# A hybrid encoder block: x and mem read already turned, and the first chunk of the cross-attention keys computed ahead of x

## The diff under test

The host lays out x and mem turned as well (x_turned, mem_turned), the parameter vectors as one [128, 75] array (rows), and router_b and the lam vectors already repeated over the partitions. The turned mem, the rows and then kv0's weights are read first; x, and x turned, come behind them. kv0 becomes the first chunk of ORDER and of TensorE's program: it runs on mem multiplied by its gain only (VectorE takes the even slices, ScalarE the odd), and VectorE multiplies its result by mem's norm factors later. For x, ScalarE sums the squares of the first 128 tokens and VectorE those of the second; the factors go on the diagonal of a matrix, which a product with ones spreads over all partitions, and VectorE scales the turned x, slice by slice, in place. mem's factors are made in the same way behind in3, and memT and kv0's result are scaled by them. Hunks that only name buffers or pass an argument on are left out.

```diff
--- before.py
+++ after.py
@@ -76,7 +76,7 @@
 
 
 PRE_CHUNKS = {}
-for _w, _m, _ns in (("in", "w_in", (2, 3, 6, 0, 1, 4, 5, 7, 8, 9, 10, 11, 12)), ("kv", "wkv_x", (0, 1, 2, 3, 4, 5)),
+for _w, _m, _ns in (("kv", "wkv_x", (0,)), ("in", "w_in", (2, 3, 6, 0, 1, 4, 5, 7, 8, 9, 10, 11, 12)), ("kv", "wkv_x", (1, 2, 3, 4, 5)),
                     ("out", "w_out", range(4)), ("kv", "wkv_x", (6,)), ("wq", "wq_x", range(4)), ("kv", "wkv_x", (7,)),
                     ("wo", "wo_x", range(4))):
     for _n in _ns:
@@ -249,13 +248,11 @@
         def chunk(label, bank=None):
             place(label, ORDER.index(label) % 2 if bank is None else bank)
 
-        for n in range(4):
-            place(f"xT{n}", 2 + n)
-        place("prm", 6)
+        chunk("kv0")
+        place("x_factors", 2)
         chunk("in2")
         chunk("in3")
-        for n in range(4):
-            place(f"memT{n}", 2 + n)
+        place("mem_factors", 3)
         chunk("in6")
         chunk("in0")
         place("ksum", 6)
@@ -386,20 +382,13 @@
             r = ROW[name] + n0
             return prm[:, r:r + n].unsqueeze(2).to_broadcast([P, n, P])
 
-        def rows_dma(eng, rows):
-            for name, n in rows:
-                src = a[name]
-                src = src[0].rearrange("h n -> (h n)") if name == "r_k" else src[0]
-                eng.dma_start(prow[ROW[name]:ROW[name] + n, :], src.rearrange("(r p) -> r p", p=P)).then_inc(sem("rows_in"), 16)
-
         block = ctx.enter_context(nc.Block())
 
 
         @block.sync
         def _(sp):
-            for i in range(NT):
-                sp.dma_start(h[:, i, :], a["x"][0, i * P:(i + 1) * P, :]).then_inc(sem(f"x{i}_in"), 16)
-            rows_dma(sp, ROWS[7:])
+            sp.dma_start(memT.rearrange("p k t -> p (k t)"), a["mem_turned"]).then_inc(sem("memT_in"), 16)
+            sp.dma_start(prm[:, :], a["rows"]).then_inc(sem("rows_in"), 16)
 
             w1v, w2v = a["moe_w1"], a["moe_w2"]
 
@@ -429,16 +418,19 @@
                 if n >= PRE:
                     product(sp, ORDER[n - PRE])
                 sp.dma_start(ring[:, n % PRE, :], a[w][part]).then_inc(landed[n % PRE], 16)
-                if n == 1:
+                if n == 0:
+                    for i in range(NT):
+                        sp.dma_start(h[:, i, :], a["x"][0, i * P:(i + 1) * P, :]).then_inc(sem(f"x{i}_in"), 16)
+                    sp.dma_start(xT.rearrange("p k t -> p (k t)"), a["x_turned"]).then_inc(sem("xT_in"), 16)
+                if n == 2:
                     sp.dma_start(memN[:, :, :], a["mem"][0].rearrange("(i p) d -> p i d", p=P)).then_inc(sem("mem_in"), 16)
                 if n == 2:
                     sp.dma_start(lora[0:64, :], a["w2"][0]).then_inc(sem("lora_in"), 16)
                     sp.dma_start(lora[64:128, :], a["a2"][0]).then_inc(sem("lora_in"), 16)
                     sp.dma_start(g2s[:, :], a["g2"][0]).then_inc(sem("lora_in"), 16)
                     sp.dma_start(rws[:, :, :], a["router_w"][0].rearrange("(k p) e -> p k e", p=P)).then_inc(sem("router_in"), 16)
-                    sp.dma_start(rbs[:, :], a["router_b"].to_broadcast([P, E])).then_inc(sem("router_in"), 16)
-                    for m, name in enumerate(("lam_q1", "lam_k1", "lam_q2", "lam_k2")):
-                        sp.dma_start(lamv[:, m, :], a[name].to_broadcast([P, HD])).then_inc(sem("lam_in"), 16)
+                    sp.dma_start(rbs[:, :], a["router_b"]).then_inc(sem("router_in"), 16)
+                    sp.dma_start(lamv.rearrange("p m k -> p (m k)"), a["lam_rows"]).then_inc(sem("lam_in"), 16)
                 if n >= ORDER.index("out0") + PRE and early:
                     if n == ORDER.index("out0") + PRE:
                         sp.wait_ge(sem("mixers_through"), 1)
@@ -586,18 +576,22 @@
 
             act.wait_ge(sem("ones_ready"), 1)
             link(s.activation(st[:, 63:64], ones[:, 0:1], ACT.Square))
-            for i in range(NT):
-                act.wait_ge(sem(f"x{i}_in"), 16)
-                link(s.activation(squares[:, :], h[:, i, :], ACT.Square, accum_out=st[:, 2 + i:3 + i]))
-                act.sem_inc(sem("x_stat_ready"), 1)
-            act.wait_ge(sem("mem_in"), 16)
-            sumsq(memN, 0)
-
+            act.wait_ge(sem("rows_in"), 16)
+            act.wait_ge(sem("memT_in"), 16)
+            for k in range(1, KC, 2):
+                r = ROW["mem_norm_g"] + k
+                s.activation(memT[:, k, :], memT[:, k, :], ACT.Copy, scale=prm[:, r:r + 1]).then_inc(sem("mem_gained_odd"), 1)
+            act.wait_ge(sem("x0_in"), 16)
+            s.activation(squares[:, :], h[:, 0, :], ACT.Square, accum_out=st[:, 2:3]).then_inc(sem("x_stat_ready"), 1)
+            act.wait_ge(sem("x_stat_ready"), 1)
             def copy(dst, name, view=None):
                 src = product(act, name)
                 drain(s.activation(dst, view(src) if view else src, ACT.Copy), name)
 
             two = lambda v: v.rearrange("p (a b) -> p a b", a=2)
+            copy(kmT[:, 0:2, :], "kv0", two)
+            act.wait_ge(sem("mem_in"), 16)
+            sumsq(memN, 0)
 
             def unshifted(m):
 
@@ -670,7 +664,6 @@
             for j in range(P // SUB):
                 act.dma_start(XTb[SUB * j:SUB * j + SUB, :, :, SUB * j:SUB * j + SUB].rearrange("c i h a -> c (i h) a"),
                               blocks[1, j].rearrange("q c a -> c q a")).then_inc(sem("XT_in"), 16)
-            copy(kmT[:, 0:2, :], "kv0", two)
             for i in range(NT):
                 copy(Zr[:, i, :, HD:P], f"MV{i}", lambda v: v.rearrange("p (h k) -> p h k", h=NH))
             four = lambda v: v.rearrange("p (h k) -> p h k", h=4)
@@ -823,12 +816,14 @@
                 pe.wait_ge(landed[n % PRE], 16 * (n // PRE + 1))
                 return ring[:, n % PRE, :].rearrange("p (k n) -> p k n", k=KC)
 
-            def turned_parts(label, src):
+            def turned_parts(label, src, before=lambda k: None):
 
                 w = weights(label)
                 o = begin(pe, label)
                 for q in range(2):
                     for k in range(KC):
+                        if q == 0:
+                            before(k)
                         ins = t.matmul(o[:, q * T:(q + 1) * T], w[:, k, q * P:(q + 1) * P], src[:, k, :],
                                        start=(k == 0), stop=(k == KC - 1))
                         if k == KC // 2 - 1:
@@ -864,22 +859,20 @@
                 for i in range(NT):
                     turn4(f"{s}T{2 * i + q}", [src[:, i, (4 * q + m) * P:(4 * q + m + 1) * P] for m in range(4)])
 
-            def turn_rows(s, src):
+            def factors(nm, diag):
+
+                pe.wait_ge(sem(f"{nm}_diag_ready"), 1)
+                o = begin(pe, f"{nm}_factors")
                 for i in range(NT):
-                    pe.wait_ge(sem(f"{s}_scaled"), i + 1)
-                    for q in range(2):
-                        turn4(f"{s}T{2 * i + q}", [src[:, i, (4 * q + m) * P:(4 * q + m + 1) * P] for m in range(4)])
-
-            pe.wait_ge(sem("ident_ready"), 1)
-            turn_rows("x", xs)
-            pe.wait_ge(sem("rows_in"), 16 * len(ROWS))
-            o = begin(pe, "prm")
-            done(t.transpose(o[:, 0:NROWS], prow[:, :], ident[0:NROWS, 0:NROWS]), "prm")
-            for q in range(4):
-                taken(pe, f"xT{q}")
-            turned("in2", xT)
+                    ins = t.matmul(o[:, i * P:(i + 1) * P], ones[:, :], diag[:, i, :], start=True, stop=True)
+                done(ins, f"{nm}_factors")
+
+            turned("kv0", memT, lambda k: pe.wait_ge(sem("mem_gained_odd" if k % 2 else "mem_gained_even"), k // 2 + 1))
+            pe.wait_ge(sem("ones_ready"), 1)
+            factors("x", xdiag)
+            turned("in2", xT, lambda k: pe.wait_ge(sem("xT_ready"), k + 1))
             turned("in3", xT)
-            turn_rows("mem", memN)
+            factors("mem", mdiag)
             turned("in6", xT)
             turned("in0", xT)
             pe.wait_ge(sem("kksq_ready"), 1)
@@ -944,9 +937,7 @@
 
             chunk_products(0)
             natural("in12", xT)
-            for q in range(4):
-                taken(pe, f"memT{q}")
-            turned("kv0", memT)
+            pe.wait_ge(sem("memT_ready"), 1)
             chunk_products(1)
             pe.wait_ge(sem("rk_ready"), 1)
             for m in range(2):
@@ -1331,30 +1322,44 @@
                 link(v.tensor_scalar(x, x, 1.0 / width, eps, ALU.mult, ALU.add))
                 rsqrt(x, x, wk[:, 0:c1 - c0], wk[:, 32:32 + c1 - c0])
 
-            def take_rows(s, dst, g):
-
+            def spread(nm, c0, diag):
+
+                rstd(c0, c0 + NT, D, EPS)
                 for i in range(NT):
-                    for q in range(2):
-                        nm = f"{s}T{2 * i + q}"
-                        o = four(product(dve, nm))
-                        drain(v.tensor_tensor(dst[:, 4 * q:4 * q + 4, i * P:(i + 1) * P], o, gbc(g, 4 * q, 4), ALU.mult), nm)
-
-            for i in range(NT):
```

(75 more changed lines are left out.)

## What the kernel has to compute

```python
def rms_norm(x, g):
    y = x * rsqrt(mean(x * x, axis=-1, keepdims=True) + 1e-5)
    return y * g

proj = rms_norm(x, norm1_g) @ w_in                   # 1024 -> 3328 columns: RWKV7 r, k, v, loras, then q, k, v
y_rwkv = rwkv7_group(token_shifted(proj[:, :1792]))  # 8 heads of 64, done in chunks of 32 tokens
y_diff = diff_attn_group(proj[:, 1792:])             # 4 heads, two softmaxes each
h = x + concat(y_rwkv, y_diff) @ w_out
kv = rms_norm(mem, mem_norm_g) @ wkv                 # 1024 -> 2048 columns: keys, then values
h = h + cross_attention(rms_norm(h, norm2_g) @ wq, kv) @ wo
h = h + moe(rms_norm(h, norm3_g))                    # top 4 of 32 experts, clamped SwiGLU
out = rms_norm(h, final_g)
```

## The kernel as it stood

| what | value |
|---|---|
| median of 3 runs | 1317.08 us |
| profiled execution, own time | 1317.88 us |
| its span in the trace | 1316.1 us, 15449 instructions |
| TensorE (PE) busy | 1231.4 us, 94% |
| VectorE (DVE) busy | 321.6 us, 24% |
| ScalarE (ACT) busy | 199.7 us, 15% |
| GpSimd (POOL) busy | 14.2 us, 1% |
| read from HBM | 441.37 MB, 336 GB/s over the span |
| chain that ended last | PE 67%, DMA 25%, DVE 5%, ACT 2%, issue 1% |

### Profiler output for the unedited kernel

The page is one execution under the profiler, slowest core; times in us unless marked ns, Lnnn a source line. Parts: engine busy times, 40 slices in busy tenths (PEclk is TensorE's granted clock), DMA queues, the critical chain, the costliest instruction groups (busy, mean ns, idle before and its releaser), DMA issues.

```text
span 1316.1 us, 15449 instructions
## 1 busy us (share of the span) xinstructions
PE 1231.4 (94%) x6465; PEld 594.1 (45%) x6465; DVE 321.6 (24%) x778; ACT 199.7 (15%) x373; POOL 14.2 (1%) x52
## 2 busy tenths in 40 slices
PE   5999979999979999999999999999999999999996
PEld 4888867788763333333333333333333333333322
DVE  3553545220232112121121211211211112112113
ACT  2221332101111111111111111111111111111111
POOL 4000000000000000000000000000000000000000
PEclk9999979999979999999999999999999999999998
DMA  6333201393279999999999999999999999999992
GB/s 217 129 128 105 72 2 43 121 411 130 100 311 377 417 430 433 433 431 433 433 431 431 430 431 430 432 434 431 433 432 432 430 431 430 431 431 435 431 426 117
DMA packets 27466, 443.20 MB, mean 337 GB/s; under 512 B 8603, under 2 KB 8934, under 8 KB 10534
## 3 DMA queue, kind: packets, MB, share of 16 engines
q1 hardware_dynamic: 22706, 442.15, 79.7%
q10 hardware_dynamic: 4724, 0.55, 0.3%
HBM read 441.37 MB, written 1.31 MB: 336 GB/s over the span
## 4 chain that ended last, share of the span: by engine, by line
PE 67%; DMA 25%; DVE 5%; ACT 2%; issue 1%; ACTq 0%; DVEq 0%
PE ps L1241 21%; PE ps L1268 13%; DMA arena<-in_moe_w 12%; DMA ring<-in_moe_w 12%; PE ps L832 9%; PE ps L852 6%; PE ps L1175 4%; PE ps L1193 3%; DMA ring<-in_wq_x 1%; PE ps L1181 1%; PE ps L1231 1%; ACT arena L808 1%; PE ps L859 1%; PE ps L1003 1%; PE ps L1186 1%
## 5 line engine op out<-in xcount | busy, mean ns | idle before, releaser
L1241 PE MATMUL ps<-ring,arena 128*64 128x512 f32 x1216 | 267.6, 594 | 12.9 <-DMA ring<-in_moe_w 12.9
L1241 PE MATMUL ps<-arena 128*64 128x512 f32 x832 | 183.4, 594 | 9.6 <-DMA arena<-in_moe_w 9.6
L1241 PEld LDWEIGHTS ps<-ring,arena 128*64 128x64 f32 x1216 | 84.8, 137 | 193.8 <-issue 172.7
L1268 PE MATMUL ps<-ring,arena 128*64 128x512 f32 x640 | 141.7, 595 | 0.8
L1740 DVE TENSOR_SCALAR arena<-ps 128x512 f32<-128x512 f32 x32 | 22.1, 691 | 449.1 <-PE ps L1241 449.1
L804 ACT ACTIVATE arena<-arena 128x512 f32<-128x512 f32 x32 | 20.1, 629 | 710.6 <-DVE arena L1740 710.6
L1241 PEld LDWEIGHTS ps<-arena 128*64 128x64 f32 x832 | 58.0, 137 | 133.7 <-issue 117.9
L832 PE MATMUL ps<-arena,ring 128*128 128x256 f32 x480 | 107.6, 386 | 4.7 <-DVE arena L1340 3.0
L832 PEld LDWEIGHTS ps<-arena,ring 128*128 128x128 f32 x480 | 92.4, 194 | 19.2 <-issue 6.4
L1268 PE MATMUL ps<-arena 128*64 128x512 f32 x384 | 85.0, 595 | 0.0
L1268 PEld LDWEIGHTS ps<-ring,arena 128*64 128x64 f32 x640 | 47.6, 137 | 81.5 <-issue 80.3
(11 more groups left out here) (267 smaller groups left out, 856.5 us busy)
## 6 DMA issues: line engine op xcount, KB each, us to landing
ring<-in_moe_w SPq DMA_DIRECT2D x55, 4096.0 KB, 37.4
arena<-in_moe_w SPq DMA_DIRECT2D x38, 4096.0 KB, 37.4
ring<-in_w_in SPq DMA_DIRECT2D x13, 1024.0 KB, 4.8
ring<-in_moe_w SPq DMA_DIRECT2D x6, 2048.0 KB, 9.9
ring<-in_wkv_x SPq DMA_DIRECT2D x8, 1024.0 KB, 4.9
ring<-in_w_out SPq DMA_DIRECT2D x4, 1024.0 KB, 4.7
ring<-in_wq_x SPq DMA_DIRECT2D x4, 1024.0 KB, 9.2
ring<-in_wo_x SPq DMA_DIRECT2D x4, 1024.0 KB, 4.8
```

What stands on the lines that cost most here:

```text
L1241: ins = t.matmul(ps[c * BLK:(c + 1) * BLK, 4 + b, :], xeT[:, col:col + BLK], w[:, f0:f0 + 512], start=False, stop=(k == KC - 1), skip_grou ...
L1268: ins = t.matmul(ps[c * BLK:(c + 1) * BLK, 7, :], acT[:, col:col + BLK], w[:, f0:f0 + 512], start=(k == 0), stop=(k == KC - 1), skip_group ...
```

## A guess before measuring

TensorE's order was taken to bound the projection chunks, with an earlier start reaching the end one to one. 2.95 us at the front and about 3.3 at kv0's old place made 6.2, from 1317.08 to 1310.9 us, range 1307.6 to 1314.2.

## Timing with the edit

New time over old: 0.9972, so close to no change.

Over 20 executions of each kernel the changed one took 1315.38 us (median; 1310.51 to 1318.09) and the one before 1319.34 us (1316.61 to 1323.56). The ratio is 0.9972 with a 95% interval of 0.9964 to 0.9981, so about 3.7 us less (0.0028 of 1319.34); the two medians differ by 3.96 us. The 1317.08 us ahead of the prediction was the median of the first three of those executions and lay 2.3 us low. Two later groups of runs gave 0.9960 (0.9945 to 0.9975) and 0.9969 (0.9956 to 0.9981).

What follows compares the result with a forecast made beforehand.

Steps and rivals of the forecast that it cites:

- The start: Kernel front: kv0's inputs in at about 7.9 us, kv0 ends near 17.5, in2 starts at 18.6, 0.95 later than before.
- the slow start: First chunk of the projections: whichever runs first takes 9.6 us, where later chunks take 6.9; kv0 was to pay it.
- The sum at in6: Front up to in6: 0.95 lost at in2, 2.65 saved in in2 and in3, 1.25 on mem's transposes; 2.95 us earlier.
- the return at kv0's old place: Ahead of the second half of the chunk products: about 3.3 of kv0's 6.91 us return, as VectorE is busy until 137.15.
- an earlier start should reach the end one to one: Expert stage behind TensorE's chain: it streams weights, so the whole 6.2 us was to reach the end.
- The strongest rival to the forecast: Front and kv0's old place: in2 delayed to 22 us, return lost, about 1320 us; slower had chance 0.04.
- the bounce of the inverses through DRAM: At kv0's old place, within the rival: the block inverses' trip through DRAM takes the return of about 3.3 us.

## Afterwards

### Why the prediction held at the front and missed the end

The main cause of the gain is that x and mem arrive turned. With kv0, the first chunk of the cross-attention keys, put back alone at its old place ahead of the second half of the RWKV chunk products, the kernel took 1312.27 us, 7.0 us less than the kernel before beside it (1319.30), and z1, the first products of the RWKV solve, came forward by 5.76 us (150.93 to 145.17). The whole change brought z1 forward by 5.92 us in its best trace and by 3.07 and 2.85 us in two others. The difference between these is the granted clock behind the wait that kv0 left at its old place: this is the loss that the change itself brought. At the end 3.7 us were gained where 6.2 were forecast; how much of that loss is in the difference, and how much lies in later stretches at half clock, isn't shown.

- The start was forecast step by step, and the trace has it nearly so. The turned mem and kv0's weights were to be in at 7.9 us: kv0 began at 8.27. kv0 was to take the slow start of 9.6 us: it took 8.99. in2, the first chunk on x, was to start at 18.6 and in fact started at 18.48. in2 and in3 were to take 13.8 us instead of 16.48: 14.05. The sum at in6, the third chunk on x, was 2.95 us, measured 2.91.
- The first step that failed is the return at kv0's old place. This was to give back 3.3 of its 6.91 us, because VectorE's block inverses keep the evictions back. It gave 3.0 in the first trace (5.92 less 2.91), and 0.2 and 0.3 in the next two, where in6 to z1 took 114.85 and 114.71 us, against 115.05 before. What the forecast left out is what TensorE does in the rest of that time: it waits 2.98 us, and behind that wait its granted clock is 0.50 for 3.5 to 10 us. In two of three traces of the unchanged program this moved z1 from 145.0 to 147.9 and 148.1. With unused products in the wait the clock stayed at 1.00 and the stretch from in6 to z1 took 111.61 us, that is 3.4 us returned, which is the size that the forecast gave.
- The second step that failed is "an earlier start should reach the end one to one". Between z1 and the first expert the stages run partly at the lower clock, differently from trace to trace: this stretch took 246.96 us before and 248.00, 244.82 and 249.12 us in three traces of the changed kernel. In the first pair of traces the gain was 5.92 us at z1, 4.49 behind the mixers, 6.03 at the router logits and 4.88 at the first expert. The 6.03 is partly luck, as the trace before lost 1.69 us to half clock in three weight chunks at 253 us that ran at full clock in the other. The loss in the router stage came with a mean granted clock of 0.76 after the change and 0.80 before. From the first expert's products to the end it takes 918.2 us before and 918.2, 919.1 and 923.3 after, so the step held for the experts in two traces of three. Over all executions with a clock record the mean is 0.979 in 32 of the changed kernel and 0.981 in 27 of the kernel before.
- The strongest rival to the forecast was that in2 would be held back to 22 us by x queued behind 2.1 MB, the slow start paid twice, and the return lost to the bounce of the inverses through DRAM. None of it came: the statistics of x ended under kv0, in2 and in3 ran at full pace, and VectorE's evictions, not the bounce, ended TensorE's wait.
- The time fell outside the range for two reasons of about the same size. The medians differ by 3.96 us, not by 6.2, which is 2.2 us of the miss. And the 1317.08 us that the forecast started from, a median of three, was 1319.34 over 20 executions, which is 2.3 us, while single executions of one kernel spread over 7 us. The ratio forecast was 0.9953, that measured 0.9972.

The Trainium skill, page "TensorE: Matmul & The Clock Gate", section "What's actually happening", says that TensorE's clock follows how busy the engine has been recently, with two levels, and that the same kernel, run again, has a different number of its first matmuls at the lower one. The three traces of the changed kernel show a spread of this kind behind a wait: the same 2.98 us were followed by 3.5, 10 and 10 us at 0.50.

What stays open is how the missing 2.5 us divide between the wait in kv0's old place, the mixers and the router stage. Later z1 doesn't always reach the end: the second trace of the changed kernel had z1 2.85 us later than the first and its first expert 0.33 us earlier. Unused products in kv0's old place took 1.6 us off the median, which the intervals don't separate from nothing. In the router stage they took 2.4 us off the kernel before, which its interval separates from nothing, and 3.1 us off the changed one, where the intervals just overlap. That the earlier start itself makes the router stage slower is suggested by one trace before against three after, and not shown.

### What to carry to other kernels

Work that is taken out of the middle of a chain can leave a wait behind it: before moving a product to a better place, look at what ends next at its old one, and count a hole on TensorE twice, for the wait and for the clock behind it. Compare two placements of the work, not only the new one with the old kernel: here the inputs laid out on the host gave the gain, and moving kv0 on top of them gave 0.16 us at z1 in the best trace and cost 2.7 and 2.9 us there in two others. And where a kernel spreads over 7 us from run to run, a forecast of 6 us needs a base that is more than a median of three, and a loss of 2 us needs more than one trace of each kernel to be placed.

### What was not expected of the hardware

The same program, with in6 (the third chunk on x) started within 0.4 us of the same time, had TensorE at half clock for 3.5 us in one execution and 10 us in two others, behind the same wait of 2.98 us; z1 (the first products of the RWKV solve) moved by 2.9 to 3.1 us. Another wait, of 3.08 us at about 250 us, was followed by half clock in the trace of the kernel before and in two of the changed kernel with unused products in other places (22.65 to 22.66 us for the three chunks behind it), and by full clock in the three traces of the changed kernel without them (20.97). Whichever chunk ran first was slow though the granted clock in the profile is 1.00 there: 8.99 us for kv0 against 6.91 for later chunks, and 16.97 us for in2 and in3 when they came first, against 14.05 behind kv0. Its length also varied, from 8.61 to 9.92 us for kv0.
